# Transposing the normalised input and the attention output by DMA, in a new written order

**Profile.** The page is one execution under the profiler, slowest core; times in us unless marked ns, Lnnn a source line. Parts: engine busy times, 40 slices in busy tenths (PEclk is TensorE's granted clock), DMA queues, the critical chain, the costliest instruction groups (busy, mean ns, idle before and its releaser), DMA issues.

```text
span 346.5 us, 8275 instructions; the slowest of 8 cores (340.9 to 346.5 us)
## 1 busy us (share of the span) xinstructions
PE 326.6 (94%) x2512; PEld 208.5 (60%) x2512; DVE 219.8 (63%) x471; ACT 212.8 (61%) x440; POOL 66.8 (19%) x129
## 2 busy tenths in 40 slices
PE   5998689999999989999999999999999999999990
PEld 2345336877567656765677656856677556866650
DVE  1447615987888699749873888355672665165635
ACT  2588616887355854587549746667557547665624
POOL 5556302313043220022002200003000000000001
PEclk9999969999999999999999999999999999999996
DMA  7999997498505623603053002400033002300113
GB/s 142 205 183 209 197 222 121 105 199 235 165 2 174 177 67 118 216 13 124 3 175 114 1 3 85 160 2 3 0 124 121 2 3 71 112 3 0 55 69 121
DMA packets 11051, 35.53 MB, mean 103 GB/s; under 512 B 1377, under 2 KB 1905, under 8 KB 11010
## 3 DMA queue, kind: packets, MB, share of 16 engines
q1 hardware_dynamic: 8418, 27.41, 23.6%
q0 software_dynamic: 2448, 7.08, 14.1%
q10 hardware_dynamic: 144, 0.52, 0.4%
HBM read 33.70 MB, written 8.39 MB: 121 GB/s over the span
## 4 chain that ended last, share of the span: by engine, by line
PE 86%; DMA 5%; ACT 2%; issue 2%; DVE 2%; POOL 1%; DVEq 0%; ACTq 0%; POOLq 0%
PE bank L594 17%; PE bank L504 16%; PE bank L536 14%; PE bank L486 9%; PE bank L614 8%; PE bank L428 6%; DMA wag<-w_ag 4%; PE bank L457 2%; PE bank L468 2%; PE bank L416 2%; PE bank L400 2%; PE bank L559 1%; PE bank L479 1%; PE bank L622 1%; PE bank L514 1%
## 5 line engine op out<-in xcount | busy, mean ns | idle before, releaser
L727 ACT ACTIVATE pTb<-bank 128x512 bf16<-128x512 f32 x128 | 74.8, 598 | 42.2 <-PE bank L594 37.7
L594 PE MATMUL bank<-qr,keys 128*128 128x512 bf16 (+1 forms) x160 | 54.6, 357 | 0.0
L594 PE MATMUL bank<-qa,keys 128*128 128x512 bf16 (+1 forms) x160 | 54.5, 357 | 0.0
L614 PEld LDWEIGHTS bank<-Vaug,pTb 128*128 128x128 bf16 x512 | 38.1, 98 | 21.9 <-issue 1.8
L614 PE MATMUL bank<-Vaug,pTb 128*128 128x129 bf16 x512 | 48.4, 220 | 0.4 <-ACT pTd L737 0.2
L1005 POOL TENSOR_SCALAR stat<-stat 128x1 f32<-128x1 f32 (+1 forms) x31 | 10.2, 329 | 196.4 <-DVE junk L983 140.3
L486 PE MATMUL bank<-wag,xnT 128*128 128x512 bf16 x128 | 32.8, 403 | 3.8 <-DMA wag<-w_ag 3.7
L504 PE MATMUL bank<-xnT,wpi 128*128 128x256 bf16 x256 | 30.4, 273 | 0.0
L504 PE MATMUL bank<-xnT,wpg 128*128 128x256 bf16 x256 | 29.6, 273 | 0.0
L945 DVE TENSOR_TENSOR y<-bank,y 128x512 f32<-128x512 f32 x28 | 19.3, 689 | 16.0 <-PE bank L536 16.0
L536 PE MATMUL bank<-wo,poT 128*128 128x512 bf16 x112 | 28.7, 379 | 0.2 <-issue 0.2
(11 more groups left out here) (124 smaller groups left out, 559.1 us busy)
## 6 DMA issues: line engine op xcount, KB each, us to landing
xt<-x SPq DMA_DIRECT2D x15, 512.0 KB, 7.2
y<-x SPq DMA_DIRECT2D x14, 512.0 KB, 4.3
out<-y SPq DMA_DIRECT2D x14, 512.0 KB, 2.8
rot<-rot_t SPq DMA_DIRECT2D x8, 384.0 KB, 7.2
wo<-w_o POOLq DMA_DIRECT2D x4, 512.0 KB, 9.1
wag<-w_ag POOLq DMA_DIRECT2D x2, 512.0 KB, 13.3
wpg<-w_pg POOLq DMA_DIRECT2D x2, 512.0 KB, 20.7
wpi<-w_pi POOLq DMA_DIRECT2D x2, 512.0 KB, 22.9
```

The source lines that it names most:

```text
L594: ins = e.matmul(s_bank(st)[:, cols], lhsT=keys[:, half, which], rhs=of(q), start=(half == 0 and k == 0), stop=(half == 1), skip_group_che ...
L614: ins = e.matmul(o_ap(p, hp, h, i, 0, 129), lhsT=pt[:, 256 * h + 128 * i:256 * h + 128 * i + 128], rhs=Vaug[:, m, 2 * hp + h, 0:129], star ...
L727: e.activation(out=pt[:, :], in_=s[:, 0:512], func=AF.Exp, scale=SCALE).then_inc(s_ex, 1)
```

**Starting point.**

| what | before |
|---|---|
| median of 3 runs (lowest to highest) | 346.2 us (346.17 to 346.47) |
| the profiled execution: its own time | 348.16 us |
| the profiled execution: span on its slowest core (core 3) | 346.5 us |
| spans of the 8 cores | 340.9 to 346.5 us |
| busy on core 3: TensorE, its weight loads | 326.6 us (94%), 208.5 us (60%) |
| busy on core 3: VectorE, ScalarE, GpSimd | 219.8 us (63%), 212.8 us (61%), 66.8 us (19%) |
| chain that ended last, by engine | TensorE 86%, DMA 5%, ScalarE 2%, VectorE 2% |

**Reference program.**

```python
u = rmsnorm(h, norm_g) @ w_in
pool_in, pool_gate, c_q, c_kv, k_r, attn_gate = jnp.split(u, SPLIT_POINTS, axis=-1)
pool_out = jax.nn.silu(pool_gate) * pool_mixer(pool_in, pool_w, pool_scale)

q = (rmsnorm(c_q, q_norm_g) @ w_q_b).reshape(B, L, 4, 128 + 64)
q_rope = apply_rope(q[..., 128:], cos[:, None, :], sin[:, None, :])
kv = (rmsnorm(c_kv, kv_norm_g) @ w_kv_b).reshape(B, L, 4, 128 + 128)
k_nope, v = kv[..., :128], kv[..., 128:]
k_rope = apply_rope(k_r, cos, sin)
attn = mla_attention(q_nope, q_rope, k_nope, k_rope, v, chunk_id)   # chunk-causal softmax, chunks of 64
attn_out = jax.nn.silu(attn_gate) * attn

h = h + jnp.concatenate([pool_out, attn_out], axis=-1) @ w_out
return rmsnorm(h, final_norm_g)[:, 16:]
```

**Change tried.** The transposes of tiles 7 to 16 (`xtr`) and of the attention output of groups 0 to 6 (`ot`) leave the plan of TensorE, ScalarE and VectorE. SyncE issues a DMA transpose from SBUF to SBUF for them: one of 128x1024 bf16 for each tile, once `xs` is written and the units that read the old content of that buffer are done, and two of 128x512 for each group, once `ao` is written. Readers wait for the DMA's semaphore. Those units take no PSUM bank any more. The orders `EARLY`, `LATENT`, `POOLING`, `PROJECT` and `HOT` are rewritten as a whole (`HOT` holds 56 matmuls in place of 54). In `PROJECT`, `ot` stands at 0 in place of 0.17 and the first `op` at 0.22 in place of 0.19.

```diff
+XT_DMA = 7
...
 LATENT = {
-    "xtr0": 0.03, "sq0": 0.08, "sq1": 0.081, "xtr1": 0.17, "lat0": 0.27, "lat1": 0.28, "xs0": 0.32, "cn0": 0.34,
...
+    "xtr0": 0, "sq0": 0, "xs0": 0.05, "lat0": 0.09, "xtr1": 0.131, "lat1": 0.14, "cn0": 0.21, "ctr0": 0.35, "sq1":
+    0.36, "cn1": 0.37, "xs1": 0.44, "ctr1": 0.48, "v1": 0.57, "v2": 0.64, "v0": 0.76, "qa0": 0.8, "qa1": 0.88,
...
 PROJECT = {
-    "ot": 0.17, "op00": 0.19, "op01": 0.38, "ssq0": 0.53, "op10": 0.56, "op11": 0.64, "fin0": 0.92, "ssq1": 0.96,
-    "fin1": 0.97}
+    "ot": 0, "op00": 0.22, "op01": 0.44, "ssq0": 0.54, "op10": 0.56, "op11": 0.64, "fin0": 0.92, "ssq1": 0.98,
+    "fin1": 0.99}
 
 EARLY = """
...
+    qa10 v20 ctr6 pg01 qr11 sq8 pim qr20 sc000 qa20 pi00 pi01 xtr7 pv000 xtr8 sc001 xs7 sc010 xs8 sq9 sc011 win00
+    pv001 v10 win01 v21 win02 mean00 qr21 v11 lat7 win03 lat8 pi10 sc100 pv010 xs9 ao00 pi11 mean01 ctr7 pv011 cn7
+    sc101 cn8 ctr8 sc102 ao01 pm00 ot0 sc103 pm01 sc110 qa30 win10 pv100 qa31 win11 pv101 qr30 pv102 y sc111 v31
+    pg11 mean10 pv103 load5 ao10 v30 op000 win12 op001 win13 v22 mean11 pg10 qa21 pm10 sc112 xtr9 ssq0 op010 qr31
...
     for k, at in LATENT.items():
+        kind, t = what[k][:2]
+        if kind in ("sq", "xs") and t > NT or kind == "xtr" and t >= XT_DMA:
+            continue
+        out.append((at, what[k]))
+        if kind == "xs" and t >= XT_DMA:
+            out.append((at + 0.0005, ("xtr", t)))
...
+def on_pe(e):
+
+    if e[0] == "xtr":
+        return e[1] < XT_DMA
+    if e[0] == "ot":
+        return e[1] == NP - 1
+    return e[0] in ON_PE
...
+        def xn_landed(e, t):
+            e.wait_ge(d_xn[t % 3], 16 * len(range(XT_DMA + (t - XT_DMA) % 3, t + 1, 3)))
...
                 elif kind == "lat":
...
-                    after(("xtr", t))
+                    if t < XT_DMA:
+                        after(("xtr", t))
+                    else:
+                        xn_landed(e, t)
...
                         if c == 4 and first(("attn", p)):
-                            after(("ot", p))
+                            if on_pe(("ot", p)):
+                                after(("ot", p))
+                            else:
+                                e.wait_ge(d_aoT[p % 2], 32 * (p // 2 + 1))
...
+                elif kind == "xtr" and not on_pe(ev):
+                    t = ev[1]
+                    p = (t - 1) // 2
+                    if p >= 3:
+                        for unit in [("lat", 2 * p - 4)] + [(k, p - 3, i) for k in ("ga", "pi", "pg") for i in range(2)]:
+                            b2, n2 = ring[unit]
+                            e.wait_ge(filled[b2], n2)
+                    e.wait_ge(s_xs, t + 1)
+                    e.dma_start_transpose(out=xn_of(t), in_=xs[t % 3][:, :]).then_inc(d_xn[t % 3], 16)
+                elif kind == "ot" and not on_pe(ev):
+                    p = ev[1]
+                    if p >= 2:
+                        b2, n2 = ring["op", p - 2, 1, 1]
+                        e.wait_ge(filled[b2], n2)
+                    e.wait_ge(s_ao, 8 * (p + 1))
+                    for i in range(2):
+                        e.dma_start_transpose(out=aoT[p % 2][:, :, 128 * i:128 * i + 128],
+                                              in_=ao[p % 2][:, i, :]).then_inc(d_aoT[p % 2], 16)
```

More of the change, by code:

```diff
@@ L33 @@
 ON_PE = ("gb", "xtr", "lat", "ctr", "wa", "qa", "qr", "v", "ga", "pim", "pi", "pg", "pm", "ot", "op", "lot", "lop")
+XT_DMA = 7
 AHEAD = 2
 LATENT = {
-    "xtr0": 0.03, "sq0": 0.08, "sq1": 0.081, "xtr1": 0.17, "lat0": 0.27, "lat1": 0.28, "xs0": 0.32, "cn0": 0.34,
-    "cn1": 0.37, "ctr0": 0.43, "xs1": 0.46, "ctr1": 0.52, "qa1": 0.57, "v1": 0.62, "qa0": 0.67, "v0": 0.72, "v2":
-    0.77, "qr0": 0.92, "qr1": 0.95}
+    "xtr0": 0, "sq0": 0, "xs0": 0.05, "lat0": 0.09, "xtr1": 0.131, "lat1": 0.14, "cn0": 0.21, "ctr0": 0.35, "sq1":
+    0.36, "cn1": 0.37, "xs1": 0.44, "ctr1": 0.48, "v1": 0.57, "v2": 0.64, "v0": 0.76, "qa0": 0.8, "qa1": 0.88,
+    "qr0": 0.92, "qr1": 0.94}
@@ L41 @@
 POOLING = {
-    "pi0": 0.03, "pi1": 0.07, "win0": 0.171, "win1": 0.21, "mean0": 0.28, "win2": 0.31, "win3": 0.35, "pm0": 0.48,
-    "mean1": 0.75, "pm1": 0.84}
+    "pi0": 0.06, "pi1": 0.08, "win0": 0.08, "win1": 0.21, "mean0": 0.32, "win2": 0.4, "pm0": 0.42, "win3": 0.64,
+    "mean1": 0.73, "pm1": 0.84}
 PROJECT = {
-    "ot": 0.17, "op00": 0.19, "op01": 0.38, "ssq0": 0.53, "op10": 0.56, "op11": 0.64, "fin0": 0.92, "ssq1": 0.96,
-    "fin1": 0.97}
+    "ot": 0, "op00": 0.22, "op01": 0.44, "ssq0": 0.54, "op10": 0.56, "op11": 0.64, "fin0": 0.92, "ssq1": 0.98,
@@ L54 @@
-    pi11 sc102 pv100 ao01 ctr8 cn8 qa21 sc103 pm00 v30 sc110 ot0 qa30 v31 y pv101 win10 v10 pm01 sc111 load5 qa31
-    pv102 qr30 pv103 win11 op000 v22 mean10 pg11 win12 op001 pg10 ao10 v32 op010 pv110 sq10 sc112 win13 pm10
-    mean11 op011 ssq0 qr31 pm11 ssq1 fin0 xs10 sc113 fin1 pv111"""
+    sq0 gb1 sq1 gb2 rot0 xs0 gb0 load0 xtr0 xs1 sq2 xtr1 xs2 lat0 load1 cn0 xs3 xtr2 sq3 lat1 lat2 sq4 xtr3 rot1
+    cn1 ctr0 cn2 xs4 load2 ctr1 ctr2 wa0 lat3 wa1 load3 xtr4 v02 qr00 qr01 sq5 sq6 lat4 xs5 load4 v00 xtr5 xs6
@@ new lines @@
+    xtr6 qa01 sq7 lat5 cn3 lat6 ctr3 ga10 cn4 ctr4 ga01 v01 load6 v12 cn5 qa11 ga00 qa00 qr10 ctr5 cn6 pg00 ga11
+    qa10 v20 ctr6 pg01 qr11 sq8 pim qr20 sc000 qa20 pi00 pi01 xtr7 pv000 xtr8 sc001 xs7 sc010 xs8 sq9 sc011 win00
+    pv001 v10 win01 v21 win02 mean00 qr21 v11 lat7 win03 lat8 pi10 sc100 pv010 xs9 ao00 pi11 mean01 ctr7 pv011 cn7
+    sc101 cn8 ctr8 sc102 ao01 pm00 ot0 sc103 pm01 sc110 qa30 win10 pv100 qa31 win11 pv101 qr30 pv102 y sc111 v31
+    pg11 mean10 pv103 load5 ao10 v30 op000 win12 op001 win13 v22 mean11 pg10 qa21 pm10 sc112 xtr9 ssq0 op010 qr31
@@ L58 @@
+    op011 fin0 pm11 pv110 xs10 sq10 xtr10 v32 sc113 ssq1 pv111 fin1"""
 HOT = {
-    ("xtr", 0): 6, ("lat", 2): 2, ("wa", 1): 2, ("lat", 1): 2, ("v", 1, 0): 2, ("wa", 0): 10, ("ga", 1, 0): 2,
-    ("ctr", 1): 6, ("xtr", 2): 4, ("ctr", 0): 2, ("lat", 5): 2, ("xtr", 1): 6, ("ga", 0, 1): 2, ("qr", 0, 1): 6}
+    ("xtr", 0): 8, ("lat", 1): 4, ("v", 1, 0): 2, ("wa", 0): 2, ("ctr", 1): 6, ("lat", 5): 2, ("xtr", 1): 2,
+    ("ga", 0, 0): 4, ("v", 0, 0): 2, ("qr", 1, 0): 2, ("lat", 4): 2, ("lat", 0): 8, ("xtr", 5): 2, ("xtr", 3): 10}
@@ L80, in latents @@
             "qa0": ("qa", p, 0), "qa1": ("qa", p, 1), "v0": ("v", p, 0), "v1": ("v", p, 1), "v2": ("v", p, 2)}
-    return [(at, what[k]) for k, at in LATENT.items() if what[k][0] not in ("sq", "xs") or what[k][1] <= NT]
+    out = []
+    for k, at in LATENT.items():
+        kind, t = what[k][:2]
[4 more added lines that the diff above has]
+            out.append((at + 0.0005, ("xtr", t)))
+    return out
 def pooling(p):
@@ L99, in project @@
     return out
+def on_pe(e):
[4 more added lines that the diff above has]
+    return e[0] in ON_PE
 def columns(e):
+    if e[0] in ON_PE and not on_pe(e):
+        return 0
     return {"xtr": 1024, "lat": 3584, "ctr": 512, "wa": 512, "qa": 1024, "qr": 1024, "v": 512, "ga": 4096, "pim": 1800,
@@ L161, in schedule @@
             for k in ("ga", "pi", "pg"):
-                assert max(at[k, p, 0], at[k, p, 1]) < at["xtr", 2 * p + 7], k
+                assert max(at[k, p, 0], at[k, p, 1]) < at["lat", 2 * p + 7], k
             assert at["sc", (p, 1, 2 * p + 1)] < min(at["qa", p + 3, 0], at["qa", p + 3, 1], at["qr", p + 3, 0])
@@ L209, in build_nc @@
     for e in plan:
-        if e[0] in ON_PE:
+        if on_pe(e):
             assert e not in ring, e
@@ L324, in build_nc @@
         d_rot = [sem("d_rot%d" % i) for i in range(2)]
+        d_xn = [sem("d_xn%d" % i) for i in range(3)]
+        d_aoT = [sem("d_aoT%d" % i) for i in range(2)]
         (d_grow, d_ident, d_psc, d_gfin, d_rotm, d_wlat, d_wlat2, d_wag, d_wpi, d_wpg, d_wo, d_wqT, d_wkT, d_wqr,
@@ L390, in pe @@
                 kind = ev[0]
-                if kind in ON_PE:
+                if on_pe(ev):
                     b, n = ring[ev]
@@ L408, in pe @@
                              stop=True).then_inc(filled[b], 1)
-                elif kind == "xtr":
+                elif kind == "xtr" and on_pe(ev):
                     t = ev[1]
@@ L516, in pe @@
                     ins.then_inc(filled[b], 1)
-                elif kind == "ot":
+                elif kind == "ot" and on_pe(ev):
                     p = ev[1]
@@ L780, in dve @@
                             e.wait_ge(emptied[b2], n2)
-                    if t >= 3:
+                    if t >= XT_DMA + 3:
+                        xn_landed(e, t - 3)
+                    elif t >= 3:
                         b2, n2 = ring["xtr", t - 3]
@@ L917, in dve @@
                         if p >= 2:
-                            b2, n2 = ring["ot", p - 2]
-                            e.wait_ge(filled[b2], n2)
+                            e.wait_ge(d_aoT[p % 2], 32 * (p // 2))
                     for h in range(2):
```

**Estimate beforehand.** The prediction took TensorE, almost without a gap from 60 us on, as the bound: 346.2 - 7.7 (transposes) + 0.4 (zero matmuls) + 0.5 (stall) = 339.4 us, with a range of 333.5 to 350.0 us.

**Outcome.** Change in run time: -1.2%.

The changed kernel takes 342.03 us (median of 4 runs, 340.98 to 343.26) against 346.32 us (4 runs): ratio 0.9878, 95% interval 0.9844 to 0.9911, so 4.3 us or 1.2% faster. The profiled execution took 342.06 us, its span on the slowest core (core 1) is 340.5 us, and the spans of all cores are 336.9 to 340.5 us.

A forecast was written before the change was run, and what follows sets the result against it.

The forecast's parts named there:

- TensorE is the bound: From 60 us on TensorE is busy almost without a gap; work taken off it shortens the end by its own length.
- 0.45 us for each unit of eight transposes: On TensorE, eight 128x128 transposes of a tile or attention output hold the chain for 0.45 us.
- forecast 7.7 us for seventeen units: Ten tile transposes and seven of the attention output taken off TensorE gain 17 x 0.45 = 7.7 us.
- The copies off ScalarE and VectorE give nothing directly: Copies taken off ScalarE and VectorE, busy about half of the time, give no direct gain.
- The rewritten early list (`EARLY`, up to group 2) counted as zero: The rewritten early order may give or take about 2 us; counted as zero.
- VectorE and ScalarE busy about half of the time: Where the change acts, from 60 us on, both engines are busy about half of the time.
- The 0.4 us forecast for two more matmuls on zeros: Two more matmuls on zeros on TensorE cost 2 x 0.22 = 0.4 us.
- 0.5 us of stall for the first two DMA transposes: Tiles 7 and 8, transposed some 5 us before first use with DMA engines 0.73 busy, stall 0.5 us.
- the 2.8 to 7.2 us that plain transfers suggested: A 256 KB DMA transpose lands within the 2.8 to 7.2 us of plain 512 KB transfers.
- no stall, with 9 us or more to land in: Attention output's DMA transposes have gate and pool-gate matmuls and 0.22 of a stretch to land, 9 us or more.
- The way to the other side, late landings: Landings take two to three times plain; seven output projections wait 2 us, tiles 7, 8 4 us: about 357 us; slower: 0.26.

**Why the prediction was right, and where its sum was off.**

The kernel was forecast at 339.4 us and faster; it took 342.0, and is faster. The main cause of the gain is TensorE's own time: the change takes transposes off an engine that has hardly a gap from group 2 on. It shows in one run: with eight transposes of the identity put back on TensorE for each unit that had gone to the DMA engines, and nothing reading them, the kernel took 0.51% more than the kernel before, 6.0 us above the change. ScalarE and VectorE stayed relieved in that run, so their copies are not what these 6.0 us came from. That the forecast came within 3 us is in part luck: the stretches from group 2 on gained 2.1 us beyond the transposes, which it had not counted, against 3.3 us that the early list lost.

- **TensorE is the bound, and 0.45 us for each unit of eight transposes.** Right. In the stretches of groups 2 to 5, each with three such units, putting them back cost 1.3 to 1.4 us a stretch, and 0.4 to 0.5 us in those of groups 6 and 7, with one. Of the forecast 7.7 us for seventeen units (a unit is one tile's or one group's eight transposes), 6.3 belong to the fourteen of those stretches, and 6.2 arrived. The three ahead of group 2 gave nothing: there TensorE waits for other things, and putting them back moved the start of group 2 by 0.1 us.
- **The copies off ScalarE and VectorE give nothing directly.** Right as far as it was shown. The stretches gained 2.1 us beyond the transposes (227.7 us from group 2 to the end before, 225.6 with the idle transposes put back, 219.4 after the change, by the cores' medians), all of it in groups 2 to 4. The wait lists show 1.2 us of it: on core 3 of the kernel before, TensorE waited 0.8 us in front of transposes of a latent for a bank that VectorE empties, and twice 0.2 us; on core 1 of the changed kernel these waits are gone. The old order with the DMA transposes, which relieves ScalarE and VectorE of the copies as well, kept that wait at 0.7 us and took 35.0 and 37.8 us for groups 3 and 4, 0.5 and 0.7 more than the change. So the new order, and not the missing copies, made the gain in these two groups; for group 2 it was not isolated.
- **The rewritten early list (`EARLY`, up to group 2) counted as zero.** This is the term that was mis-sized: it cost 3.3 us, where the forecast allowed 2 us either way. Group 2 began at 103.3 us, the median of the cores, in place of 100.0. From the first scores to group 2 TensorE waited 3.4 to 6.0 us on the eight cores, where it had waited 0 to 2.6. On all cores the new list waits there 1.4 to 1.6 us for a bank that ScalarE empties, 0.7 us for VectorE and 0.25 us; on four of the eight cores the first output projection waits 2.0 to 3.7 us, on two of them for the output weights by the trace; on the other two the trace names ScalarE, and I take it for the same wait. In the kernel before the weights were waited for on three cores, for 1.1 to 2.6 us. On the two cores that began group 2 last the granted clock from 62 to 100 us was 0.96 besides, 1.00 on the others. The forecast had VectorE and ScalarE busy about half of the time; that holds at 260 us, but from 60 to 80 us they were busy for 17.7 and 16.2 of 20 us, and that is where the waits for them begin. The 0.4 us forecast for two more matmuls on zeros lie in the same list, and no run shows them by themselves.
- **0.5 us of stall for the first two DMA transposes.** About right: one core of eight waited 0.9 us for a tile, the others not at all. A transpose of 256 KB landed in 3.0 to 5.6 us on the slowest core, within the 2.8 to 7.2 us that plain transfers suggested. For the attention output the forecast counted no stall, with 9 us or more to land in: on core 1 it was 6.8 to 11.8 us. The landings took 2.4 to 4.6 us there, except group 0's, with 9.0 and 10.0 us beside the load of the output weights. Two cores waited 0.4 and 0.5 us for it; on core 1 the wait for the weights ended at about the time of the landing and covered it.
- **The way to the other side, late landings, is real but cost little here.** The new order is what keeps it off. With the old order and the DMA transposes alone the kernel was 3.5% slower than before, with TensorE waiting 11.0 us for two tiles and 4.4 us for the attention output on the slowest core. With the new order alone, transposes on TensorE at places that the change leaves unused, it was 4.3% slower, 9.2 us of it in waits for ScalarE's copies where the DMA transposes need no copy. As written, each half loses, and only together they gain; other places for TensorE's transposes in the new order were not tried.

The sum as the traces give it, by the cores' medians: 343.7 us of span, + 3.3 up to group 2, - 8.3 in the stretches of groups 2 to 7 (6.2 of transposes and 2.1 beyond them), is 338.7 us, against a median span of 338.9; the part from the last group's output projection on is 16.0 us in both.

Whether the 3.3 us can be had back is only partly settled. Loading the output weights 14 us earlier ended that wait and made the kernel 3.0 us slower than the change, since the transposes of tiles 7 and 8 then landed up to 10.5 us after issue, the latents waited 3.6 to 5.2 us for them, and the granted clock from 62 to 100 us fell to 0.91 on all cores. Putting the early transposes back on TensorE changed nothing (0.9871 against 0.9878). With the old early list, its zero matmuls and those transposes on TensorE, group 2 began 3.7 us sooner, and its stretch became 3.9 us longer (36.1 against 32.2, by the medians of cores 4 to 7; 34.0 to 39.1 on all), with waits of 0.9 to 3.8 us for a transpose of the attention output on all eight cores and a granted clock of 0.91 to 0.96 on five. That kernel took 0.9891 of the time before, with an interval from 0.9804 to 0.9977, which takes in the change's 0.9878. So the cost lies in the new early list with its zero matmuls, which were not told apart, but up to group 3 the lists only move it about; a list that does without it was not found.

**What to carry to other kernels.**

Work taken off an engine counted in full here where that engine had no gaps (6.2 us for fourteen units), and almost not at all where it waits (0.1 us for three); so count the units stage by stage, and do not multiply by their total number. A transpose by DMA trades engine time for some microseconds of landing, and it needs an order that issues it well ahead of its reader, here by 4.9 to 37.1 us on one core: judge the transfer and the order as one change, since here either alone lost, by 3.5% and 4.3%. Where the DMA engines are busy with weight loads, an earlier load is not free (here it cost 3.0 us); look at what it will sit in front of.

**What the runs showed of the hardware.**

A DMA transpose from SBUF to SBUF is cut very small: the profile page's count of packets under 512 B went from 1377 to 19553, 18,176 more for 4.46 MB more in all, about 245 B each on average. The landings in the changed kernel (shortest, median, longest, in us), first of tiles with 256 KB, then of halves of the attention output with 128 KB:

```profile
DMA to landing us min/median/max: 3.0/3.6/5.6
...
DMA to landing us min/median/max: 2.4/2.8/10.0
```

Plain stores of 256 KB in the same execution (count, size, median):

```profile
out<-xt SPq DMA_DIRECT2D x4, 256.0 KB, 2.3
```

The Trainium skill, Advanced Engine Details and Errata, section X-Bar Transpose (TRN2), says that transpose DMAs are as fast as regular ones. By the time from issue to landing the trace agrees only roughly: 256 KB took 3.6 us in the median and at least 3.0, where plain stores of 256 KB took 2.3 and of 512 KB 2.9 in the median, though to HBM and at another time of the execution.

SyncE spent 1.2 us in the median issuing a transpose and 0.3 us for most plain transfers of the changed kernel. With a weight load beside them it was held at the issue: 8.04 us for two, with a DMA share of 1.04 from 67 to 76 us on that core.

After TensorE had idled, the clock fell. On core 1 of the changed kernel, in the columns of the stretches above:

```profile
85.00:90.00 5.00, 2.55 (x24) 1.98 (x23) 4.63 (x13) 3.24 (x5) 0.00 (x0) 1.00 1.46 163
90.00:95.00 5.00, 3.08 (x9) 1.16 (x10) 0.49 (x2) 0.21 (x1) 0.00 (x0) 0.66 0.70 232
```

After the 3.7 us wait that began at 88 us the granted clock was 0.66 over 5 us, so part of it at the lower of the two levels, 1.2 GHz. The first matmuls of the output projection then took 1.87 us for four, against 1.02 us on core 0, which had waited 2.8 us for the same load and kept a clock of 1.00. So a wait can cost more than its length. Core 1, then core 0 (start, length, and the wait before):

```profile
91.92 1.87 PE L567 MATMUL bank<-wo,poT 128*128 128x512 bf16 x4 [3.67 <-DMA wo<-w_o]
...
91.12 1.02 PE L567 MATMUL bank<-wo,poT 128*128 128x512 bf16 x4 [2.82 <-DMA wo<-w_o]
```
